# Turning one token block before a feed-forward part, the other amid its first products

### What is the reference?

```python
def swiglu(x, w_gate, w_up, w_down):
    return (jax.nn.silu(x @ w_gate) * (x @ w_up)) @ w_down
# first block, each of two layers
h = h + 0.5 * swiglu(rmsnorm(h, ffn1_norm), ffn1_w_gate, ffn1_w_up, ffn1_w_down)
u = rmsnorm(h, mix_norm)
...
h = h + merged @ w_out
h = h + 0.5 * swiglu(rmsnorm(h, ffn2_norm), ffn2_w_gate, ffn2_w_up, ffn2_w_down)
h = h + jax.nn.sigmoid(rmsnorm(h, ple_norm) @ ple_gate_w) * (p_i @ ple_proj_w)
# second block, each of two layers
x = layer_norm(DN_ALPHA * x + mix, ln1_g[layer], ln1_b[layer])
f = swiglu_2(x, ...) if layer % 2 == 0 else moe_swiglu(x, ...)
x = layer_norm(DN_ALPHA * x + f, ln2_g[layer], ln2_b[layer])
```

### Which lines change?

In `ffn`, TensorE turns block 0 only, and turns block 1 inside the first gate and up product, after the first four of eight feature tiles of block 0 (twelve products). ScalarE and VectorE are reordered to match: two slabs are split between the blocks where none stood split, the norm of the second block kind makes the low part of block 0 before it finishes block 1, and ScalarE writes the high part of a block right behind its deviation. At the start the small parameters are loaded after the first slabs, and the first gain row is asked for before ScalarE waits for the tokens and constants.

```diff
@@ sync
             sp.dma_start(ht3, x_t).then_inc(S["setup_in"], 16)
-            sp.dma_start(par[:, :], params).then_inc(S["setup_in"], 16)
             sp.dma_start(con[:, :], const).then_inc(S["setup_in"], 16)
...
                 sp.dma_start(raw3[:, r, :], stream[r]).then_inc(S[f"slab_in{r}"], 16)
+            sp.dma_start(par[:, :], params).then_inc(S["par_in"], 16)
@@ tensor
-            def ffn(chunks):
-                c.align()
+            def ffn(src, chunks):
+
+                turn_tokens(src, 1)
...
                             if b == 0 and i == 4:
+                                if k == 0:
+                                    turn_block(src, 1)
                                 w[1] = slab()
...
             def layer1(l):
-                turn_tokens(u3)
-                ffn(CHUNKS)
+                ffn(u3, CHUNKS)
@@ scalar
-            def deviations():
+            def deviations(turned=True):
...
+                    if turned:
+                        x_hi(b)
...
             def layer1(l):
                 if l == 0:
+                    load_gain()
                     act.wait_ge(S["setup_done"], c.at("setup_done", 1))
-                    act.wait_ge(S["setup_in"], 48)
-                    load_gain()
-                    load_gain()
-                    load_small(0)
+                    act.wait_ge(S["setup_in"], 32)
                 c.align()
+                if l:
+                    ahead(c.get("slab") + 1)
                 for b in range(2):
                     squares(b, l > 0)
                     x_hi(b)
+                    if b == 0 and l == 0:
+                        ahead(1)
                 roots(0, 2)
+                if l == 0:
+                    load_gain()
+                    load_small(0)
...
                     c.align()
+                    ahead(c.get("slab") + 1)
                     deviations()
-                    x_hi(0)
-                    x_hi(1)
@@ vector, rms_late
+                    if into is None:
+                        if b:
+                            x_lo(0)
+                            ahead(c.get("slab") + 1)
+                            x_lo(1)
+                        continue
+                    if b == 0 and early:
+                        ahead(c.get("slab") + 1)
                     x_lo(b)
@@ vector, layer_norm
+                    if b and turned:
+                        x_lo(0)
                     dve.wait_ge(S["dev_ready"], c.next("dev_ready"))
...
                             ALU.mult, ALU.add).then_inc(S["u_ready"], c.one("u_ready"))
+                    if b == 0:
+                        ahead(c.get("slab") + 1)
                 if turned:
-                    x_lo(0)
                     x_lo(1)
```

More of the change, by code:

```diff
@@ L256 @@
 SEMS = """slab_in0 slab_in1 slab_in2 hi_done lo_done at_full ap_full slab_used expert_in0 expert_in1 expert_in2 expert_in3
-expert_in4 expert_in5 expert_in6 th_hi th_lo y_hi setup_in setup_done p_in
+expert_in4 expert_in5 expert_in6 th_hi th_lo y_hi setup_in par_in setup_done p_in
 row_in0 row_in1 var_ready dev_ready sw_in sw_hi sw_ready acc_full g_full t_full u_ready x_hi h_hi ss_ready rinv_ready pr_ready sp_ready ple_mul
@@ L590, in turn_block, with turn_tokens @@
                     m.then_inc(S["t_full"], 1)
-            def turn_tokens(src):
+            def turn_tokens(src, blocks=2):
                 c.align()
-                turn_block(src, 0)
-                turn_block(src, 1)
-            def ffn(chunks):
-                c.align()
+                for b in range(blocks):
+                    turn_block(src, b)
+            def ffn(src, chunks):
+                turn_tokens(src, 1)
                 def gate_up(k):
@@ L1115, in layer2 @@
                 row_tiles(x2mv, 2 * OUT_ORDER[3], False, True)
-                turn_tokens(ht3)
                 if l == LAYERS - 1:
+                    turn_tokens(ht3)
                     route()
@@ L1120, in layer2 @@
                 else:
-                    ffn(CHUNKS)
+                    ffn(ht3, CHUNKS)
                     turn_tokens(ht3)
@@ L1151, in _ @@
             pe.wait_ge(S["setup_done"], c.at("setup_done", 1))
-            pe.wait_ge(S["setup_in"], 48)
+            pe.wait_ge(S["setup_in"], 32)
             for l in range(layers1):
@@ L1481, in layer1 @@
                 r = lambda k: rows8[0:4, k * T:(k + 1) * T]
+                if l == 0:
+                    act.wait_ge(S["par_in"], 16)
                 n = take()
@@ L1736, in layer2 @@
                     moe()
-                    deviations()
+                    deviations(False)
                 else:
@@ L1833, in add_acc, with rms_late @@
                 return into
-            def rms_late(into):
+            def rms_late(into, early=True):
                 c.align()
@@ L2063, in layer1 @@
                     dve.wait_ge(S["setup_done"], c.at("setup_done", 1))
-                    dve.wait_ge(S["setup_in"], 48)
-                rms_late(add_gated if l else None)
+                    dve.wait_ge(S["setup_in"], 32)
+                rms_late(add_gated if l else None, l > 0)
                 ffn(CHUNKS, of_token, lambda k: split_small() if k == 5 else None)
                 rms_full(add_acc(0.5))
+                if l == 0:
+                    dve.wait_ge(S["par_in"], 16)
                 r = lambda k: rows8[0:4, k * T:(k + 1) * T]
@@ L2270, in layer1 @@
                 slab()
-                rms_late(late)
+                rms_late(late, False)
                 for j in range(4):
```

### What did one profiled run look like?

One profiled execution on the slowest core, in us unless ns is written; L12 is line 12 of the kernel. 1 busy time (PEld: TensorE's weight loads), 2 busy tenths in 40 slices (PEclk: granted clock), 3 DMA queues, 4 the chain that ended last, 5 costly groups with the idle time before them and its releaser, 6 DMA issues.

```text
span 3276.9 us, 41014 instructions
## 1 busy us (share of the span) xinstructions
PE 3053.5 (93%) x16672; PEld 2615.1 (80%) x16672; DVE 2035.7 (62%) x2116; ACT 1619.0 (49%) x1720; POOL 0.6 (0%) x8
## 2 busy tenths in 40 slices
PE   6989999999989999997879987879999999999997
PEld 5879997877879997876767877768878888888886
DVE  4456665545446665557765577655585567547988
ACT  4446654444446654445424453334464455446775
POOL 0000000000000000000000000000000000000000
PEclk9999999999999999998999998989999999999999
DMA  5534445544544444543224532044586568557995
GB/s 201 193 135 159 147 168 177 192 171 153 184 145 154 144 176 172 186 161 129 88 84 178 183 130 91 27 180 180 199 305 241 176 248 303 185 181 294 360 348 216
DMA packets 84849, 601.24 MB, mean 183 GB/s; under 512 B 9408, under 2 KB 10176, under 8 KB 13120
## 3 DMA queue, kind: packets, MB, share of 16 engines
q1 hardware_dynamic: 80928, 586.75, 49.0%
q10 hardware_dynamic: 3744, 11.95, 1.0%
HBM read 597.61 MB, written 1.05 MB: 183 GB/s over the span
## 4 chain that ended last, share of the span: by engine, by line
PE 84%; DVE 10%; ACT 3%; issue 2%; DMA 1%; ACTq 0%; DVEq 0%; SPq 0%
PE actb L502 48%; PE acc L502 22%; PE dveb L502 11%; DVE wl L1773 2%; ACT wh L1177 2%; PE dveb L588 1%; DVE mix L2054 1%; PE dveb L620 1%; PE dveb L663 1%; DVE mix L2485 0%; DVE mix L2369 0%; DVE x L1818 0%; DVE ht L1832 0%; PE acc L782 0%; DVE mix_r L1996 0%
## 5 line engine op out<-in xcount | busy, mean ns | idle before, releaser
L1773 DVE TENSOR_TENSOR wl<-raw,wh 128x2048 fp32r<-128x2048 f32 x407 | 931.6, 2291 | 654.0 <-ACT wh L1177 651.3
L502 PE MATMUL actb<-wh,x 128*128 128x512 f32 (+1 forms) x3760 | 1091.5, 371 | 11.3 <-DVE wl L1773 11.3
L1177 ACT ACTIVATE wh<-raw 128x2048 fp32r<-128x2048 f32 x407 | 777.7, 1913 | 556.4 <-PE acc L502 287.6
L502 PEld LDWEIGHTS actb<-wh,x 128*128 128x128 f32 x3760 | 688.5, 190 | 134.4 <-DVE wl L1773 11.9
L502 PE MATMUL acc<-wh,x2m 128*128 128x512 f32 x2104 | 691.0, 399 | 14.6 <-DVE wl L1773 7.4
L502 PE MATMUL actb<-wl,x 128*128 128x512 f32 (+1 forms) x1880 | 694.8, 370 | 0.0
L502 PEld LDWEIGHTS acc<-wh,x2m 128*128 128x128 f32 x2104 | 397.7, 189 | 98.1 <-issue 15.2
L1773 DVE TENSOR_TENSOR wl<-mix,wh 128x2048 fp32r<-128x2048 f32 x150 | 343.8, 2292 | 175.5 <-ACT wh L1177 172.2
L502 PE MATMUL acc<-wl,x2m 128*128 128x512 f32 x1052 | 412.1, 392 | 0.0
L502 PEld LDWEIGHTS actb<-wl,x 128*128 128x128 f32 x1880 | 357.3, 190 | 59.3 <-issue 0.5
L1177 ACT ACTIVATE wh<-mix 128x2048 fp32r<-128x2048 f32 x150 | 287.5, 1916 | 176.1 <-PE acc L502 90.5
(11 more groups left out here) (360 smaller groups left out, 2785.1 us busy)
## 6 DMA issues: line engine op xcount, KB each, us to landing
raw<-stream SPq DMA_DIRECT2D x293, 1024.0 KB, 4.8
mix<-experts SPq DMA_DIRECT2D x150, 1024.0 KB, 4.8
raw<-experts SPq DMA_DIRECT2D x114, 1024.0 KB, 4.8
gain<-rows_w ACTq DMA_DIRECT2D x16, 512.0 KB, 4.2
mix<-const ACTq DMA_DIRECT2D x1, 1216.0 KB, 5.5
ht<-x_t SPq DMA_DIRECT2D x1, 1024.0 KB, 4.8
mix<-gmlp_w ACTq DMA_DIRECT2D x2, 512.0 KB, 4.9
out<-ht SPq DMA_DIRECT2D x2, 512.0 KB, 2.6
```

The source lines that it names most:

```text
L502: return pe.matmul(out, lhs, rhs, start=start, stop=stop, skip_group_check=True)
L1177: go(wh[:, d * SLAB:(d + 1) * SLAB], raw_at(m), ACT.Copy).then_inc(S["hi_done"], c.one("hi_done"))
L1773: TT(wl[:, d:d + SLAB], raw_at(m), asf(wh[:, d:d + SLAB]), ALU.subtract).then_inc(S["lo_done"], c.one("lo_done"))
```

### What were the times without the change?

| what | before |
|---|---|
| time, median of 3 | 3282.94 us |
| profiled execution, its own time | 3278.74 us |
| its span in the trace | 3276.9 us |
| TensorE matmul busy | 3053.5 us (93%) |
| VectorE busy | 2035.7 us (62%) |
| ScalarE busy | 1619.0 us (49%) |
| TensorE granted clock, mean | 0.971 |
| chain that ended last | PE 84%, DVE 10%, ACT 3%, issue 2%, DMA 1% |

### What did the forecast say?

TensorE was taken to bound the feed-forward parts but not their entries; 13 us there plus 9 at the start minus 4.5 behind the last dense part gave 17.5 us less: 3266 us, 3257 to 3276 in 8 of 10 cases.

### What happened to the run time?

Run time went down by 0.69%.

The changed kernel takes 3261.29 us (median of 6 runs, 3259.32 to 3262.11), the kernel before in the same rounds and earlier 3283.86 us (3281.27 to 3284.68). The ratio is 0.9931 with a 95% interval of 0.9919 to 0.9944: 22.6 us faster.

A forecast was written before the change was run, and what follows sets the result against it.

The forecast's parts named there:

- The four later entries: Feed-forward entries after the start: twelve block 0 products fill TensorE's gap, 2.1 to 4.5 us each, about 13 us in all.
- The start: Kernel start: gain row asked for first, first product at about 17.5 us instead of 29.06 us; 9 us taken as saved.
- the discount for the second turn: Kernel start: only 9 us of the first product's earlier start is counted, since the second turn now follows the products.
- Behind the last dense part two slabs are split: Before block 1's norm there, VectorE splits two slabs, 2 x 2.3 us; about 4.5 us are added.
- Elsewhere the added splits find nothing to split: Away from the last dense part's exit, VectorE's added slab splits find nothing left to split; no cost counted.
- What is gained remains at the end: TensorE bounds what follows, so the summed saving of 17.5 us should remain.

### Why the prediction held, and where its sizes were off

Measured were 22.6 us less, forecast were 17.5 us (3266 us, in a range of 3257 to 3276 us that holds the measured 3261.29 us). The main cause is that TensorE no longer stands idle at the heads of the feed-forward parts: turning block 1 amid the first products is worth 12.7 us (with both blocks turned first again and all else kept, the kernel took 3273.95 us), and the new order of loads and first slab splits brings the first product of the kernel from 29.06 us to 15.88 us, worth 12.4 us in the traces. A slab split within VectorE's chain (2.2 us) and slower products behind the last dense part take 4.0 us back.

- *The four later entries save about 13 us, 2.1 us each at the slow pace and up to 4.5 us if TensorE keeps its pace.* Right in mechanism: 4.94, 4.14, 3.66 and 0.90 us in the traces, 13.6 us in all. That the sum fits so well is partly luck, as three entries came out in the upper part of the 2.1 to 4.5 us or above it, and the fourth below it. TensorE did keep its pace in the first three: in the 8 us behind the second turn the granted clock was 1.00, and with both blocks turned first it was 0.77, 0.91 and 0.87 there. The fourth, in the second block, gains little, since TensorE idles there through the longer norm and its twelve products took 5.46 us at a granted clock of 0.50. Twelve thrown-away products in each of these three gaps of the old kernel, with no work moved, gained 7.1 us (4.4 us in its trace), so of the 12.7 us that the three gain in the traces a third to a little over a half is the clock, and the rest is put down to the moved products.
- *The start saves 9 us.* Mis-sized: 12.4 us. The first product was put at about 17.5 us and came at 15.88 us, and the discount for the second turn, which now follows the products (29.06 - 17.5 - 9 = 2.6 us), was too large: that turn took 0.87 us. With the new order of loads alone, the old kernel took 3276.08 us, 7.2 us less, and its first product came at 21.58 us; the split of the first two slabs between the blocks brings it forward by another 5.6 us (to 16.01 us with both blocks turned first). Measured up to the last low part behind the first feed-forward part, the loads give 7.36 us and the splits 5.76 us, and the moved turn costs 0.72 us: at the start both turns would have fitted in before the first product.
- *Behind the last dense part two slabs are split, 4.5 us lost.* Mis-sized: one slab, 2.20 us, and 2.06 us in the chain. The feed-forward part leaves one slab split behind it; the description of the kernel ahead of the prediction said none. With that split alone taken out of the norm the kernel took 3257.13 us and the 2.2 us went from the chain.
- *Elsewhere the added splits find nothing to split.* Right: in the trace after, VectorE splits no slab between the blocks at the four later entries or ahead of the experts.
- *What is gained remains at the end.* Mostly: of 27.5 us gained up to the end of the last dense part, 23.4 us are left at the end of the trace. The exit of that part takes 2.06 us, and 1.91 us go in the mixing of the last layer, where TensorE sets the end and three groups of products took 20.59 us instead of 17.84 us at a lower granted clock (0.64 and 0.68 in the two long groups, before 0.74 and 0.77). They took 20.26 to 20.59 us in all three kernels with the new order of VectorE's work, and 17.82 to 17.84 us in all four traces with the old order; why the clock falls lower there stays open.

So the forecast was low by about 5 us. By the traces the start gave 3.4 us more and the exit took 2.4 us less than forecast; small gains and losses of other stretches make up the difference.

### What carries over to other kernels?

Where a matrix engine waits for a second tile's chain, give it the first tile's products meanwhile, in the program's order; besides the moved work, that saved here the slow products that followed the gap. At the start, where the second turn fitted into a wait anyway, the same move gained nothing. Count what is already done before adding work "in idle time" of another engine: a split put between two links of that engine's own chain cost its full length here, 2.20 us. Before a trace is subtracted from another, compare each one's own time with the timed runs, for one lucky stretch can hide some microseconds.

### What did the runs show of the hardware?

TensorE's pace behind a gap: in the kernel before, behind the 3.21 us of idleness and the second turn of part 2, 15 products ran in 4.7 us (granted clock 0.62), and as many with both blocks turned first (0.61); with twelve products in that gap, useful or thrown away, 22 ran (1.00). A mean of 0.61 is a mix of the two levels, 1.2 and 2.4 GHz; at the entry of the second block's dense part 0.50 was granted from 1699.5 to 1705.9 us, the lower level throughout. The Trainium skill (TensorE: Matmul & The Clock Gate, "What's actually happening") says that the clock gate passes either half of the pulses of a 2.4 GHz clock or all of them; the stretches at 0.50 and 1.00 agree. Even useless products pay: 36 more of them made the old kernel 7.1 us faster.

The granted clock also varies from run to run at one place: the twelve products behind the second part took 2.86 us in one trace of the kernel before and 4.38 us in another.
